# GpSimd's ticks for landed rows and freed result buffers replaced by waits on the transfers' own semaphores

### What does this kernel compute?

```python
def grouped_expert_mlp(xf, eid, top_w, w_up, w_down):
    ...
    def run(args):
        xb, e = args
        a, b = jnp.split(xb @ w_up[e], 2, axis=-1)
        return (jax.nn.silu(a) * b) @ w_down[e]

    out_buf = lax.map(run, (x_buf, blk_exp)).reshape(P, D)
    dest = jnp.zeros((M,), jnp.int32).at[order].set(dest_sorted)
    y = out_buf[dest].reshape(N, TOP_K, D) * top_w[..., None].astype(xf.dtype)
    return jnp.sum(y, axis=1)
...
    for l in range(DEPTH):
        ...
        moe = (moe_w_group[l], moe_b_group[l], moe_w_expert[l], moe_b_expert[l], moe_w_up[l], moe_w_down[l])
        hp = modulate(rms_norm(xp, norm_ffn[l]), mp[3], mp[4])
        hs = modulate(rms_norm(xs, norm_ffn[l]), ms[3], ms[4])
        xp = xp + mp[5] * hier_moe(hp, *moe)
        xs = xs + ms[5] * hier_moe(hs, *moe)
```

### What was edited?

The tick instructions `landed` and `freed` are gone. VectorE waits for `x_rows{l}_0` and `x_rows{l}_1` itself (16 counts for each gather into that landing buffer), ScalarE for `y_sent{l}_0` and `y_sent{l}_1` (16 for each scatter from that result buffer), and SyncE's loads of expert 5 for the first landing in buffer 1. The first round of ScalarE's loop is peeled. In its loop GpSimd now waits for the previous landing in a buffer before it gathers into it again, and makes the scatter's column only after the result is there; behind the loop it waits for both landings at once and no longer for the freed result buffers between the last three scatters.

```diff
--- before.py
+++ after.py
@@ -640,7 +640,7 @@
                                          htok[:, t, :]).then_inc(ev("h_sent"), 16)
                         sp.wait_ge(ev("h_sent"), 16 * NT * (l + 1))
                     if e == 5:
-                        sp.wait_ge(ev(f"landed{l}"), 2)
+                        sp.wait_ge(ev(f"x_rows{l}_1"), 16)
                     for j in range(PER_EXPERT):
                         load(n0 + PER_EXPERT * e + j)
 
@@ -1669,7 +1669,9 @@
                 def take_block(j):
 
                     act.wait_ge(ev(f"down_mm{l}"), j + (LAND + 2))
-                    act.wait_ge(ev(f"y_free{l}"), j + 1)
+                    act.wait_ge(ev(f"y_sent{l}_0"), 16 * ((j + LAND) >> 1))
+                    if not isinstance(j, int):
+                        act.wait_ge(ev(f"y_sent{l}_1"), 16 * ((j + (LAND - 1)) >> 1))
                     act.activation(arena[:, bass.ds(A_YBLK + (j & (LAND - 1)) * HALFROW, HALFROW)], PS[:, 2, :],
                                    ACT.Copy).then_inc(ev(f"yblk_c{l}"), 1)
 
@@ -1677,7 +1679,9 @@
                 for n in range(LAND):
                     gate_half(n + 1)
                     take_first(n)
-                with act.Fori(0, after4) as j:
+                gate_half(LAND + 1)
+                take_block(0)
+                with act.Fori(1, after4) as j:
                     gate_half(j + (LAND + 1))
                     take_block(j)
                 take_block(after4)
@@ -2247,7 +2251,9 @@
 
                 def take_landed(n):
 
-                    dve.wait_ge(ev(f"landed{l}"), n + 1)
+                    dve.wait_ge(ev(f"x_rows{l}_0"), 16 * ((n >> 1) + 1))
+                    if not isinstance(n, int) or n > 0:
+                        dve.wait_ge(ev(f"x_rows{l}_1"), 16 * ((n + 1) >> 1))
                     src = land[n] if isinstance(n, int) else \
                         arena[:, bass.ds(A_LAND + (n & (LAND - 1)) * HALFROW, HALFROW)]
                     dve.tensor_copy(xrow, src).then_inc(ev(f"x_taken{l}"), 1)
@@ -2543,11 +2549,6 @@
 
                     pool.tensor_tensor(pool_tick[:, i:i + 1], cst[:, 0:1], cst[:, 0:1], ALU.mult)
 
-                def tick(i, name):
-
-                    pool.tensor_tensor(pool_tick[:, i:i + 1], cst[:, 0:1], cst[:, 0:1], ALU.mult) \
-                        .then_inc(ev(f"{name}{l}"), 1)
-
                 def gather(r, col):
 
                     pool.indirect_dma_start(land[r], None, h_rows[:, :], bass.IndirectOffsetOnAxis(ap=col, axis=0),
@@ -2557,26 +2558,14 @@
 
                     pool.indirect_dma_start(y_rows[:, :], bass.IndirectOffsetOnAxis(ap=col, axis=0), yblk[r], None,
                                             bounds_check=2 * ROWS - 1, oob_is_err=False).then_inc(ev(f"y_sent{l}_{r}"), 16)
-
-                def landed(r, lap):
-
-                    pool.wait_ge(ev(f"x_rows{l}_{r}"), 16 * lap + 16)
-                    tick(4 * r, "landed")
-
-                def freed(r, lap):
-
-                    pool.wait_ge(ev(f"y_sent{l}_{r}"), 16 * lap + 16)
-                    tick(4 * r + 1, "y_free")
 
                 pool.wait_ge(ev("gating"), GATING * l + 7)
                 pool.wait_ge(ev("h_sent"), 16 * NT * (l + 1))
                 gather(0, gather_at[:, 0:1])
                 gather(1, gather_at[:, 1:2])
-                landed(0, 0)
                 for m in range(2 * LAND):
                     pool.wait_ge(ev(f"x_taken{l}"), m + 1)
                     gather(m % LAND, gather_at[:, m + 2:m + 3])
-                    landed((m + 1) % LAND, (m + 1) // LAND)
                     if m == 3:
                         pool.wait_ge(ev(f"yblk_c{l}"), 2)
                         scatter(0, scatter_at[:, 0:1])
@@ -2586,28 +2575,28 @@
 
                 with pool.Fori(0, laps) as g:
                     for r in range(LAND):
-                        pool.tensor_copy(gather_col[:, r:r + 1], gather_at[:, bass.ds(2 * g + (2 * LAND + r + 2), 1)])
+                        pool.wait_ge(ev(f"x_rows{l}_{r}"), 16 * g + 48)
+                        pool.tensor_copy(gather_col[:, r:r + 1], gather_at[:, bass.ds(2 * g + (2 * LAND + r + 2), 1)]) \
+                            .then_inc(ev(f"column{l}"), 1)
+                        pool.wait_ge(ev(f"x_taken{l}"), 2 * g + (2 * LAND + r + 1))
+                        pool.wait_ge(ev(f"column{l}"), 4 * g + (2 * r + 1))
+                        settle(4 * r + 2)
+                        gather(r, gather_col[:, r:r + 1])
+                        pool.wait_ge(ev(f"yblk_c{l}"), 2 * g + (r + 3))
                         pool.tensor_copy(scatter_col[:, r:r + 1], scatter_at[:, bass.ds(2 * g + (r + 1), 1)]) \
                             .then_inc(ev(f"column{l}"), 1)
-                        pool.wait_ge(ev(f"x_taken{l}"), 2 * g + (2 * LAND + r + 1))
-                        pool.wait_ge(ev(f"column{l}"), 2 * g + (r + 1))
-                        settle(4 * r + 2)
-                        gather(r, gather_col[:, r:r + 1])
-                        landed(1 - r, g + (2 + r))
-                        pool.wait_ge(ev(f"yblk_c{l}"), 2 * g + (r + 3))
+                        pool.wait_ge(ev(f"column{l}"), 4 * g + (2 * r + 2))
                         settle(4 * r + 3)
                         scatter(1 - r, scatter_col[:, r:r + 1])
-                        freed(r, g)
-
-                landed(1, laps + 2)
+
+                for n in range(LAND):
+                    pool.wait_ge(ev(f"x_rows{l}_{n}"), 16 * laps + 48)
                 pool.tensor_copy(gather_col[:, :], scatter_at[:, bass.ds(2 * laps + 1, LAND + 1)]).then_inc(ev(f"column{l}"), 1)
-                pool.wait_ge(ev(f"column{l}"), 2 * laps + 1)
+                pool.wait_ge(ev(f"column{l}"), 4 * laps + 1)
                 for r in range(LAND + 1):
                     pool.wait_ge(ev(f"yblk_c{l}"), 2 * laps + (r + 3))
                     settle(8 + r)
                     scatter((r + 1) % LAND, gather_col[:, r:r + 1])
-                    if r < LAND:
-                        freed(r, laps)
                 for n in range(2):
                     pool.wait_ge(ev(f"y_sent{l}_{n}"), 16 * laps + 32)
                 pool.tensor_tensor(pool_tick[:, 0:1], cst[:, 0:1], cst[:, 0:1], ALU.mult).then_inc(ev("pool_done"), 1)
```

### What does the profiler show before the change?

The page is one execution under the profiler, slowest core; times in us unless marked ns, Lnnn a source line. Parts: engine busy times, 40 slices in busy tenths (PEclk is TensorE's granted clock), DMA queues, the critical chain, the costliest instruction groups (busy, mean ns, idle before and its releaser), DMA issues.

```text
span 1304.5 us, 20851 instructions
## 1 busy us (share of the span) xinstructions
PE 1181.4 (91%) x6709; PEld 743.5 (57%) x6710; DVE 605.7 (46%) x1381; ACT 380.9 (29%) x786; POOL 437.3 (34%) x757
## 2 busy tenths in 40 slices
PE   6999998989999589999786799999799599999994
PEld 4566797555666445555342766666377355555542
DVE  3120354677776522222110739999785522222226
ACT  2120036656612401111110436665523211111111
POOL 0300000350000024444332439988600144444430
PEclk9999999979999889999998899999899799999997
DMA  9776551010052899999998911111863799999977
GB/s 378 263 288 229 202 190 33 3 66 1 1 97 114 339 368 420 423 423 423 424 423 328 341 72 65 65 49 48 262 191 126 304 394 415 361 422 422 423 285 279
DMA packets 106986, 324.84 MB, mean 249 GB/s; under 512 B 22709, under 2 KB 56475, under 8 KB 84387
## 3 DMA queue, kind: packets, MB, share of 16 engines
q1 hardware_dynamic: 86640, 290.38, 57.5%
q0 software_dynamic: 12144, 21.91, 4.7%
q10 hardware_dynamic: 8131, 11.59, 2.5%
HBM read 314.01 MB, written 26.58 MB: 261 GB/s over the span
## 4 chain that ended last, share of the span: by engine, by line
PE 66%; SPq 9%; DMA 9%; DVE 6%; issue 4%; ACT 3%; POOL 2%; ACTq 1%; POOLq 0%; DVEq 0%
PE PS L1144 13%; PE PS L1287 10%; PE PS L779 10%; PE PS L823 9%; PE PS L1166 6%; SPq L600 4%; DMA ring<-in_ada_w 4%; PE PS L1013 3%; SPq L603 3%; PE PS L1129 3%; PE PS L712 3%; DMA arena<-in_moe_w_up 2%; PE PS L1026 1%; PE PS L1056 1%; DVE arena L1771 1%
## 5 line engine op out<-in xcount | busy, mean ns | idle before, releaser
L1771 DVE TENSOR_TENSOR arena<-arena,PS 128x128 f32<-128x128 f32 (+3 forms) x109 | 40.2, 385 | 274.4 <-ACT arena L1662 273.2
L1287 PE MATMUL PS<-arena,ring 128*128 128x320 f32 x512 | 142.3, 440 | 6.2 <-issue 4.8
L2637 POOL TENSOR_TENSOR arena<-arena 128x655 f32<-128x655 f32 x91 | 129.7, 1425 | 43.3 <-ACT arena L1734 30.2
L823 PE MATMUL PS<-ring,arena 128*128 128x256 f32 (+1 forms) x640 | 142.2, 376 | 1.7 <-ACT arena L1474 1.7
L1144 PE MATMUL PS<-arena 128*64 128x256 f32 x1152 | 133.2, 383 | 8.5 <-DMA arena<-in_moe_w_up 7.5
L1144 PE MATMUL PS<-ring,arena 128*64 128x256 f32 x1056 | 126.5, 391 | 10.0 <-DMA ring<-in_moe_w_up 8.3
L823 PEld LDWEIGHTS PS<-ring,arena 128*128 128x128 f32 x640 | 115.7, 192 | 29.0 <-issue 14.5
L779 PE MATMUL PS<-arena,ring 128*128 128x320 f32 x448 | 124.0, 440 | 4.9 <-ACT arena L1749 4.8
L1287 PEld LDWEIGHTS PS<-arena,ring 128*128 128x128 f32 x512 | 98.2, 193 | 50.1 <-issue 11.6
L2372 DVE SCALAR_TENSOR_TENSOR PS<-arena,vecT,PS 128x655 f32<-128x655 f32 x124 | 112.1, 904 | 4.2
L779 PEld LDWEIGHTS PS<-arena,ring 128*128 128x128 f32 x448 | 86.4, 193 | 42.6 <-issue 7.5
(11 more groups left out here) (360 smaller groups left out, 1590.7 us busy)
## 6 DMA issues: line engine op xcount, KB each, us to landing
arena<-in_moe_w_up SPq DMA_DIRECT2D x68, 1024.0 KB, 15.9
ring<-in_moe_w_up SPq DMA_DIRECT2D x60, 1024.0 KB, 15.1
ring<-in_ada_w SPq DMA_DIRECT2D x43, 1024.0 KB, 10.2
arena<-in_moe_w_down SPq DMA_DIRECT2D x34, 1024.0 KB, 17.9
ring<-in_moe_w_down SPq DMA_DIRECT2D x30, 1024.0 KB, 16.5
arena<-y_rows ACTq DMA_DIRECT2D x10, 1024.0 KB, 8.9
ring<-in_od_w_in SPq DMA_DIRECT2D x16, 512.0 KB, 5.9
ring<-in_ev_w_in SPq DMA_DIRECT2D x7, 1024.0 KB, 15.9
```

The source lines that it names most:

```text
L823: last = pe.matmul(z_bank(i)[:, 0:n], hT[:, k, t * P:t * P + P], w[:, k, 0:n], start=(k == 0), stop=(k == KD - 1))
L1287: last = pe.matmul(PS[:, 2 * a + n, 0:SEG], w[:, k, a, :], hT[:, k, n * SEG:(n + 1) * SEG], start=(k == 0), stop=(k == KD - 1))
L2637: pool.tensor_tensor(acc, acc, prod[:, i % PRODS, :], ALU.add).then_inc(ev("conv_p"), 1)
```

### What were the times without the change?

| | |
|---|---|
| time, median of three | 1305.37 us (1304.38 to 1306.56) |
| the profiled execution | 1306.3 us, span 1304.5 us |
| PE, PEld busy | 1181.4, 743.5 us |
| DVE, ACT, POOL busy | 605.7, 380.9, 437.3 us |
| expert loop of layer 0, of layer 1 | about 461 to 696 us, 1032 to 1272 us of the span |

### What happened to the run time?

New time over old: 1.0019, so close to no change.

The changed kernel takes 1308.89 us (median of 20 runs, 1306.28 to 1311.71) beside 1306.11 us for the kernel before (1304.38 to 1308.21, 20 runs): ratio 1.0019, 95% interval 1.0013 to 1.0025. It is slower by about 2.5 us. The profiled execution has a span of 1306.9 us beside 1304.5. GpSimd's busy time fell from 437.3 to 421.3 us, so the ticks are gone as the diff says.

The account below looks back on a forecast made before the run. The prediction took TensorE to set the pace in the expert loops, so only the edges counted. Its terms there summed to -0.2 us, and it predicted 1305.1 us, range 1302.0 to 1308.5.

Parts of the forecast that it names:

- the 0.2% which got the best chance: Whole kernel: a time within 0.2% of the kernel before, chance 0.60; faster had 0.22, slower 0.18.
- The expert loop: Inside the expert loops: the ticks come out of GpSimd's slack and the added waits are met early; counted as nothing.
- The start of the layers: Each layer's start: VectorE no longer waits for the tick behind the first landed rows; -0.5 us for both layers.
- The earlier loads of expert 5: Each layer's start: SyncE's loads start about 1.5 us earlier, but the refill behind them waits for TensorE; counted 0.
- The end of layer 1: End of layer 1: ScalarE's copy no longer waits for a tick that followed its landing at once; -0.2 us.
- The end of layer 0: End of layer 0: read-back some 4 us earlier shares DMA with the last adaLN weights, +1.0 us; ScalarE's queue -0.5 us.
- ScalarE's queue: End of layer 0: the queue clears earlier, which may give 0.5 us back.
- The other way that the prediction named: End of layer 0: shared DMA holds the adaLN weights by the full 4.5 us, about 1309 us; slower had chance 0.18.

### Why the prediction missed

The prediction was no change, 1305.1 us with a range to 1308.5; the kernel took 1308.89 us, 0.19% more than before. Of the 3.8 us between the two figures 0.7 lie in the starting point, 1305.37 us over three runs and 1306.11 over twenty; the rest is a sum of -0.2 us against a measured loss of 2.5. That the ratio lies within the 0.2% which got the best chance is no merit of that sum.

**The main cause.** GpSimd's wait for a freed result buffer, which went with its tick, had a use that nobody counted on. At the end of layer 0 it held the last scatter (GpSimd's transfer of a block's results to HBM) back by some 4 us, and with it the moment when ScalarE reads 5 MB of results back. Without it that read-back goes out 16.32 us after the loop's last SiLU and not 19.74 us, while TensorE still waits for the last 1 MB tile of the next layer's adaLN weights. The two share the DMA engines, TensorE sits idle for 1.87 us before the last tile where it was 0.51 us, and its clock is at 1.2 GHz when the combine begins, the matmuls that add up each token's two results: the first 96 of them take 13.25 us where they took 10.99. With that one wait put back into the changed kernel the loss was gone (ratio 0.9996, 0.9986 to 1.0007); with the scatter left early and only the read-back held it was gone too (1.0002, 0.9989 to 1.0014); with the loads at the layer's start held instead it stayed (1.0021, 1.0010 to 1.0032). The lower clock isn't of one trace only: averaged over the timed runs the granted clock was 0.9589 and 0.9583 in two sets of runs of the kernel before, 0.9567 in the changed kernel, 0.9565 with the loads held, and back at 0.9589 with the wait put back and 0.9586 with the read-back held.

**The expert loop: nothing gained or lost.** Right. TensorE's period is 6.41 us per block in both traces, and from the first to the last SiLU of layer 0 it was 220.83 us and is 220.52. Two ticks fewer on GpSimd, each about 0.2 us, and one wait more on VectorE and ScalarE all lie in their idle time. The added wait isn't free, though: ScalarE, which now waits for three semaphores where it waited for two, starts its copy of each result after 2.65 us of idle time and not 2.51, though what it waits for last is TensorE's product in both. Inside the loop that is hidden; behind each layer's last SiLU TensorE waits for this copy, 0.91 us where it was 0.77.

**The start of the layers: 0.25 us less in each.** Half right. VectorE's wait for the first landed rows of layer 0 was 6.97 and 7.06 us in the two profiled kernels with the tick and 6.59 to 6.82 us in the five without it. But it can't be seen that TensorE got the gain: from the first gather to the first SiLU layer 0 took 15.85 and 16.06 us with the tick and 15.74 to 16.04 without, with a first block whose matmuls with the up weights took between 5.97 and 6.37 us. The earlier loads of expert 5 bought nothing, as predicted: held back again, they left the time as it was. In layer 1 those matmuls took 5.05 us and take 6.64, but this isn't the missing tick's doing: with the tick kept at the layers' start and only the early scatter they took 6.28 us, and without the tick, but with the wait at the end of layer 0 put back, 5.32.

**The end of layer 1: 0.2 us less.** Not seen. From the last SiLU to ScalarE's last copy of a result it is 6.02 us beside 5.97: the tick is gone, but TensorE's last matmuls wait 0.14 us longer for the copy before. To the end of the span it is 39.31 us beside 39.25.

**The end of layer 0: the failed step.** The prediction named this mechanism: the wait goes, the read-back leaves earlier (about 4 us; it was 3.42 us), and it shares the DMA engines with the last adaLN weights. It put 1 us on the later weights, and this was well sized: 1.07 us. It then added that tile's delay to the end as if nothing else came of it, and took 0.5 us off for ScalarE's queue, whose next work starts 31.53 us behind the last SiLU where it was 31.75, 0.22 us sooner. What it left out is the clock. The row of the kernel before that it rested on, TensorE at 712.10 waiting for the last tile, lies in a stretch in which the granted clock was 0.50 until 713 us; it rose during that tile and stayed up. In the changed kernel it rose one tile sooner and was 1.00 from 712 to 715 us, but fell to 0.50 behind the idle wait of 1.87 us, and was 0.50 from 716 to 719 us and 0.51 to 722. Two variants also had a slow combine, the changed kernel with expert 5's loads held and the kernel before with only this one wait and tick taken out; there the clock never rose ahead of it, 0.50 from 710 to 719 us, with idle waits of 1.44 and 1.60 us. With idle transposes put into TensorE's gaps in the changed kernel the tile was later still (23.62 us behind the last SiLU, 23.17 without them), the clock stayed at 1.00, the combine took 10.98 us again, and the last reciprocal of the norm behind it came after 52.78 us, against 52.76 before and 55.07 in the changed kernel. So the step that failed is the price of the later tile, taken as its delay alone: the term isn't +1.0 - 0.5 but +2.31 us up to the first conv matmul, of which 2.3 us are the slower combine. The other way that the prediction named, the adaLN weights held by the full 4.5 us and a time of about 1309 us, comes near the measured time by luck: the tile was 1.07 us late.

TensorE's lower clock of 1.2 GHz after a stretch of idle time is what the Trainium skill describes in "TensorE: Matmul & The Clock Gate", under "What's actually happening"; the changed kernel's fall from 1.00 to 0.50 behind the 1.87 us agrees. That two queues with work take turns on each DMA engine is stated by the Trainium skill in "DMA: Bandwidth & Descriptors", under "Queues, rings and completion order"; the 1.07 us by which the tile is late agree with it.

**What comes back later, and what stays open.** Of these 2.31 us the trace shows 0.80 us returned in the conv part, whose first 64 matmuls took 20.05 us before and take 19.26, the clock having been raised sooner relative to them. Then 0.97 us go again at the first block of layer 1, which was slow in just those three kernels whose combine was slow (its matmuls with the up weights took 6.28 to 6.64 us, against 5.05 to 5.32 in the four others); how the one reaches the other, 320 us later, no run here shows. And 0.92 us come back in its loop, between its first and last SiLU: it took 224.08 to 224.35 us in the four kernels with an early read-back and 225.04 to 225.11 in the three others, which isn't explained either.

The net from the first SiLU of layer 0 to the last one of layer 1 is +1.25 us; of seven profiled kernels (the two, and five variants with one thing altered in either), the four whose combine ran at 2.4 GHz lie between 795.34 and 796.08 us here, and the three where it began at 1.2 GHz between 797.33 and 797.57. The other 1.09 us of the profiled executions' difference arise ahead of the first SiLU. The extra time is there before 66 us of the span, where no line of the change is, and in the kernels without the loss as well (layer 0's first gather at 453.32 us before, 454.35 after, 454.66 with the read-back held), so it isn't the change's. So one pair of traces explains 1.25 us, and the timed runs show 2.5 us (1.7 to 3.3). The mean clock of the timed runs allows more than the trace does: 0.0022 less (0.9567 beside 0.9589) over 1306 us is, as an estimate, 5.7 us more at half the clock, or up to 2.9 us of TensorE's time. But with the idle transposes in the gaps that mean was back, at 0.9596, and the time, 1.0005 of that before (0.9992 to 1.0018), leaves open how much of the loss went with it. So that the early read-back costs the time is shown by timed runs; that most of it goes by way of the clock is shown in the trace of the stretch, and for the whole kernel it is likely and not shown. With that one tick and its wait taken out of the kernel before, and all others left in, the trace had the changed kernel's later tile and slow combine; its time, 1.0014 (0.9998 to 1.0031), leaves open whether the whole loss is there.

### What carries over to other kernels?

A wait that looks useless may be what keeps a transfer out of the way of another: before one is removed, follow what it releases to the next transfer, and ask what is on the DMA engines at that moment and who waits for it. Where TensorE works in short bursts behind a DMA stream, as at the end of layer 0, the price of a wait that grows by a microsecond can be the clock at which the next long stretch begins, and not that microsecond; read the granted clock around the row and not only the idle time in it. If the tick is to go, the read-back can be held explicitly on the stream it would disturb: no loss was measured then (1.0002, 0.9989 to 1.0014), and no gain from the missing ticks either.

### What did the runs show of the hardware?

In the traces of this stretch the granted clock weighed more than the later tile did: the same 96 matmuls took 10.98 to 10.99 us where they began at 2.4 GHz and 12.58 to 13.25 us where they began at 1.2 GHz. In the six kernels without idle transposes the cases differ by an idle wait of 0.51 to 0.56 us or one of 1.44 to 1.87 us ahead of one burst of eight matmuls. With idle transposes around it a wait of 1.78 us did no harm. The first block of layer 1 shows such a spread too, its 32 matmuls with the up weights taking between 5.05 and 6.64 us in seven kernels that issue them alike: over that block the mean granted clock was 0.72 in the kernel before and 0.55 in the changed one. Five reads of 1 MB issued 3.42 us sooner by another engine made the last 1 MB tile of a stream 1.07 us later. And one semaphore wait more ahead of ScalarE's copy put it off by 0.14 us (2.65 us of idle time in place of 2.51), though TensorE's product came last of what it waited for.
